# Two moves in an encoder kernel: when half of a weight is loaded, and how far the product with V runs behind

## The chip, the cores and the metric

The kernel runs on one core of one Trainium2 chip. The metric is device time in microseconds (us) for one execution, and lower is better. The engines are TensorE (PE in the rows, its weight loads PEld), VectorE (DVE), ScalarE (ACT), GpSimd (POOL) and SyncE (SP), which here only issues DMAs; each has its own instruction stream and meets the others through semaphores.

## The reference, cut to what matters

An encoder of two layers runs for two requests with the same weights: a short one of 512 tokens and a long one of 1024, both 1024 wide. A layer is

```python
h = rms_norm(x, g_norm) * (1 + scale) + shift
q_lat, kv_lat, k_rope, z_a, q_b, k_b, v_b, z_b = split(h @ w_in)
# group A: 8 heads, queries from rms_norm(q_lat) @ w_uq, keys and values from rms_norm(kv_lat) @ w_ukv, rotary part of 32
# group B: 8 heads over 2 key heads, queries and keys normalised, rotated by row and column
s = einsum('qd,sd->qs', q, k) * scale          # for each of the 16 heads
p = softmax(s)                                 # over all tokens, no mask
o = einsum('qs,sd->qd', p, v)
y = concat(o_a * silu(z_a), o_b * silu(z_b))
x = x + gate * (y @ w_out)
```

After two layers a final `rms_norm` gives the output of each request. Inputs and outputs are float32.

## The kernel before

The kernel runs four instances q in this order: q = 0 is the short request in layer 0, q = 1 the long one in layer 0, q = 2 the short one in layer 1, q = 3 the long one in layer 1. `short` in the code is true for q = 0 and q = 2 (`2 * S <= SMAX`). The change's name counts from one: "the second request" is q = 1.

An instance has two stages. In its **key stage** (`key_step`) the tiles of 128 tokens are normalised, transposed and multiplied with the key and value part of `w_in`, and keys and values of all tokens are left in SBUF. For q > 0 the transposed rows are also split into a high and a low float16 part and stored to DRAM (`keep_h`, line 513); at the end of the stage `load_h` (line 631) loads those of tile 0 again, and the first query products begin. The query part of `w_in`, also split into float16 parts, is the tile `Wq_parts`, eight blocks k of 896 KB each. For q = 1 and q = 3 it is resident or loaded elsewhere; for q = 2 all eight blocks are loaded by `load_parts` (line 534) in the key stage, after the second tile's rows were stored.

In its **tile stage** the queries run tile by tile: 4 tiles for a short instance, 8 for a long one. A tile has sixteen **steps** h, one for each head. For a short instance PE does in step h, in this order (`tile` of the tensor block):

- `turn(h)`: transposes the probabilities of head h, four 128x128 blocks (line 811). It needs the exponential of h.
- the side products that stand before the bar in the tables `FINISH`, `GATE_A`, `OWN` and `PREPARE`
- `scores(h + 2)`: the scores of the head after next, 512 columns (line 829). It needs the exponential of h, which frees the bank.
- `mix(h - 1)`: the product of the probabilities of head h - 1 with V, 12 small matmuls (line 1063). It waits until VectorE has written the low half of these probabilities (`pt_low`); for heads 0 and 8 also until VectorE has emptied the accumulator bank of the eight heads before (`y_ready`).
- the side products after the bar, among them z_a and z_b (the gates), q_lat, q_b, q_up (queries of the next tile) and out0, out1 (the output product of the tile before), of which the larger come in two halves /0 and /1

VectorE does in step h: the results of the side products before the bar, `row_max(h + 2)` (lines 1499, 1502), the low half of the probabilities of h (`move_pt`, line 1515) after ScalarE's high half (line 1806), in steps 8 and 0 the emptying of the accumulator bank (`outputs`, line 1541), and then the results of the side products after the bar. `outputs(0, i)` stands in step 8, `outputs(1, i - 1)` in step 0 of the following tile. ScalarE does the exponential of h + 1 (line 1794) and the high half of h (line 1806); for the gates it does a tanh first (line 1770), which VectorE waits for (line 1448). The copy of the transposed q_lat, on which `q_up0` waits, is line 1451 and follows `outputs(0, i)` in step 8.

The transposed probabilities of a short instance lie in `PT`, where two heads have room: `pt` gives head h the half h % 2.

A long instance turns every other head by a DMA transpose (`turn_rows`, line 735) out of `hT[:, 1]`, called `p_rows`. ScalarE writes the next head's rows there (line 1800) only when the transpose before has landed, VectorE adds the low half (line 1522), and SP issues the next transpose. All DMAs are issued by SP, in the order of its program. `h_stored` counts the stores of the rows, `w_parts_loaded` the blocks of `Wq_parts`, `next_stored` the stores of layer 1's parts, which q = 1 makes during its tiles.

Of the kernel before, what the change touches and what calls it, by code (L numbers as in the profile page):

```python
# [26 lines left out]
P = 128  # L27
# [5 lines left out]
HEADS = 8  # L33
# [34 lines left out]
FINISH = [{2: "y_b^T |", 11: "| out0/0", 12: "out0/1 |", 13: "| out1/0", 14: "out1/1 |"},  # L68
# [54 lines left out]
def encoder(nc, x_prompt, x_sample, c_prompt, c_sample, w_ada, b_ada, g_norm, w_in, g_qa, w_uq,  # L123
# [22 lines left out]
    with ExitStack() as ctx:  # L146
# [65 lines left out]
        p_rows = hT[:, 1, :, :].rearrange("p k n -> p (k n)").bitcast(F16)  # L212
        junk = sb("junk", [P, D + MIX + 2 * KVR], BF16)
# [179 lines left out]
        def pt(h, S, a, c):  # L393

            if 2 * S <= SMAX:
                return PT[:, a, c + h % 2 * S // P:, :]
            return (PT, PT_next)[h % 2][:, a, c:, :]
# [84 lines left out]

        block = ctx.enter_context(nc.Block())
# [3 lines left out]
        def _(sp):  # L487
# [34 lines left out]
            def load_parts(t):  # L522

                if t == 0 and q == 1:
                    for j in (-2, -1):
                        sp.wait_ge(s[f"w_stored{j % 2}"], w_stored(0, len(W_CHUNKS) + j))
                if t == 0 and q == 2:
                    for j in (0, 1):
                        sp.wait_ge(s[f"next_stored{j}"], 16 * len(HALF_CHUNKS) // 2)
                for k in (2 * t, 2 * t + 1):  # L530
                    if k < KD and q == 3:
                        continue
                    if k < KD:
                        sp.dma_start(Wq_parts[:, k, :], w_kept[l][:, k, :]).then_inc(s["w_parts_loaded"], 16)
                    elif r and k < 2 * KD - 2:
                        sp.dma_start(Wout[:, k - KD, :], w_out[l][(k - KD) * P:(k - KD + 1) * P, :]).then_inc(s["wout_loaded"], 16)

# [77 lines left out]
            for q, (l, r) in enumerate(inst):  # L615
# [30 lines left out]
                if q == 2:  # L646
                    for t in range(KD // 2):
                        load_parts(t)
                        if t == 0:
# [106 lines left out]
                def tile(i, first, last):  # L756
                    for h, names in enumerate(completed(first, last, q == 0, r)):
                        if by_rows(q, i, h):
                            turn_rows(h, i)
                        if last and h == 5 and q + 1 < len(inst):  # L760
                            first_rows(q + 1)
                        if last and h == (2 * HEADS - 2 if r else 5) and q + 1 < len(inst):
# [45 lines left out]
        def _(pe):  # L808
# [59 lines left out]
            for q, (l, r) in enumerate(inst):  # L868
# [198 lines left out]
                def tile(i, first, last):  # L1067
                    for h, (before_mix, after_mix) in enumerate(slots(first, last, q == 0, r)):
# [15 lines left out]
                        if (short or h % 2 == 0) and (h or not first):  # L1084
                            mix(h - 1, i)
# [4 lines left out]
                    if last:  # L1090
                        if not short:
                            mix(2 * HEADS - 2, i)
# [19 lines left out]
        def _(dve):  # L1112
# [114 lines left out]
            for q, (l, r) in enumerate(inst):  # L1227
# [323 lines left out]
                def tile(i, first, last):  # L1551
                    for h, names in enumerate(completed(first, last, q == 0, r)):
# [25 lines left out]
                        if h == HEADS:  # L1578
                            outputs(0, i)
                        if h == 0 and not first:  # L1580
# [541 lines left out]
```

## Time and profile before

| what | value |
|---|---|
| median of 3 runs | 2188.68 us (2180.15 to 2189.11) |
| the profiled execution | 2188.22 us |
| its span, first to last instruction | 2186.4 us |
| mean granted clock of TensorE | 0.97 of full speed |
| busy: PE, PEld, DVE, ACT, POOL | 89%, 53%, 71%, 50%, 39% |
| share of the chain that ended last: PE, DVE, DMA, ACT, POOL | 54%, 18%, 13%, 5%, 4% |
| DMA: blocks of `Wq_parts` | 16 issues of 896 KB, 7.5 us to landing (median) |
| DMA: rows loaded again (`hT<-h_transposed`) | 24 issues, 4.3 us (median) |
| DMA: rows stored (`h_transposed<-parts`) | 20 issues, 2.9 us (median) |

A busy share is an average over all stages. The chain that ended last is followed back from the last instruction: each piece is what released the next one. A wait row names the engine and line that waited, and the engine and line that released it. In a timeline a square bracket gives the idle time of the engine just before the instruction and what ended it. Pauses below 0.15 us carry no bracket.

### The profile page before, as it was taken

The page shows a single profiled execution, that of the slowest core. Times are in us where ns is not written, and L with a number is a line of the kernel's source. Part 1 is how long each engine was busy: PE and PEld are TensorE (multiplying, and loading weights), DVE is VectorE, ACT ScalarE, POOL GpSimd, SP SyncE. Part 2 cuts the span into 40 slices and gives each one's busy share as a digit, 9 for nine tenths or more (in the row PEclk, how much of TensorE's full clock was granted, in tenths as well). Part 3 has the DMA queues.
Part 4 walks back from the last instruction along what each step waited for, and adds up shares of the span by engine and source line. Part 5 has one row for each costly group of instructions (what it writes and reads, how often), then busy time and mean ns, then how long its engine had stood idle before and what let it go on. Part 6 is the DMA issues. An engine that isn't in the chain of part 4 may idle for free.

```text
span 2186.4 us, 41193 instructions
## 1 busy us (share of the span) xinstructions
PE 1943.8 (89%) x16202; PEld 1166.8 (53%) x16202; DVE 1561.6 (71%) x2582; ACT 1096.6 (50%) x2266; POOL 847.6 (39%) x1344
## 2 busy tenths in 40 slices
PE   4889998897899999899888888889789999999987
PEld 1445554464555565555554555546455555556553
DVE  4568656486988888888755665658688777777774
ACT  1234345263755556566632544536376555555553
POOL 0663340197522332243126732419752333234220
PEclk7999999999999999999998899999999999999998
DMA  9812134461455655656455001134234443434443
GB/s 330 330 49 71 66 103 170 151 246 47 78 135 137 145 126 136 152 139 146 94 171 225 21 30 39 49 128 155 58 69 98 94 72 78 97 79 83 83 88 78
DMA packets 345237, 253.79 MB, mean 116 GB/s; under 512 B 270058, under 2 KB 296784, under 8 KB 345044
## 3 DMA queue, kind: packets, MB, share of 16 engines
q1 hardware_dynamic: 345046, 251.16, 42.6%
q8 instruction: 130, 2.13, 0.4%
q14 instruction: 61, 0.50, 0.1%
HBM read 142.04 MB, written 39.88 MB: 83 GB/s over the span
## 4 chain that ended last, share of the span: by engine, by line
PE 54%; DVE 18%; DMA 13%; ACT 5%; POOL 4%; issue 4%; SPq 2%; DVEq 0%; ACTq 0%; POOLq 0%
PE psum L829 19%; PE psum L820 8%; PE psum L822 8%; PE psum L821 8%; DMA region<-hT 8%; PE psum L811 6%; PE psum L1063 5%; DVE nmax L1499 3%; DMA hT<-h_transposed 3%; POOL region L1871 2%; DVE hT L1522 2%; DVE region L1515 2%; SPq L735 1%; ACT region L1794 1%; DVE region L1448 1%
## 5 line engine op out<-in xcount | busy, mean ns | idle before, releaser
L1499 DVE TENSOR_REDUCE nmax<-psum 128x1 f32<-128x1024 f32 (+1 forms) x384 | 398.6, 1038 | 15.2 <-PE psum L829 13.9
L811 PE MATMUL psum<-ident,region 128*128 128x128 f32 (+2 forms) x2200 | 314.1, 281 | 71.8 <-DVE region L1462 19.0
L811 PEld LDWEIGHTS psum<-ident,region 128*128 128x128 f32 (+2 forms) x2200 | 248.0, 141 | 118.9 <-issue 55.2
L1871 POOL TENSOR_TENSOR region<-region,rope_sb 128x64 f32<-128x64 f32 (+3 forms) x384 | 173.4, 472 | 274.4 <-DVE region L1453 264.3
L829 PE MATMUL psum<-KTa,region 96*128 96x512 f16 x960 | 245.7, 388 | 21.0 <-ACT xn L1794 14.7
L820 PE MATMUL psum<-Wq,hT 128*128 128x512 f16 (+1 forms) x640 | 229.0, 358 | 23.6 <-DMA hT<-h_transposed 14.0
L1806 ACT ACTIVATE PT_next<-psum 128x512 f16<-128x512 f32 x256 | 139.8, 591 | 182.1 <-PE psum L811 181.7
L821 PE MATMUL psum<-Wq,hT 128*128 128x512 f16 (+1 forms) x640 | 228.1, 356 | 0.0
L822 PE MATMUL psum<-Wq,hT 128*128 128x512 f16 (+1 forms) x640 | 227.9, 356 | 0.0
L829 PE MATMUL psum<-KTb,region 128*128 128x512 f16 x640 | 171.6, 383 | 14.6 <-ACT xn L1794 9.2
L1515 DVE TENSOR_TENSOR PT_next<-psum,PT_next 128x512 f16<-128x512 f32 x256 | 164.2, 682 | 20.7 <-ACT PT_next L1806 20.5
L1871 POOL TENSOR_TENSOR scalars<-scalars 128x1 f32<-128x1 f32 x40 | 8.8, 244 | 433.2 <-ACT region L1794 433.2
L1794 ACT ACTIVATE region<-psum,nmax,scalars 128x1024 f32<-128x1024 f32 (+1 forms) x128 | 126.1, 986 | 92.2 <-DVE nmax L1502 92.0
L1794 ACT ACTIVATE region<-psum,nmax,unscale 128x1024 f32<-128x1024 f32 (+1 forms) x128 | 125.8, 983 | 84.7 <-DVE nmax L1502 84.3
L1522 DVE TENSOR_TENSOR hT<-xn,hT 128x1024 f16<-128x1024 f32 x112 | 145.4, 1298 | 29.0 <-ACT hT L1800 27.9
L1800 ACT ACTIVATE hT<-xn 128x1024 f16<-128x1024 f32 x112 | 118.4, 1057 | 91.5 <-DMA region<-hT 90.5
L829 PEld LDWEIGHTS psum<-KTa,region 96*128 96x128 f16 x960 | 92.3, 99 | 120.6 <-ACT xn L1794 20.5
L829 PE MATMUL psum<-region,hT 128*128 128x416 f32 x384 | 144.3, 530 | 12.4 <-DVE Vb L1372 9.6
L1635 ACT ACTIVATE junk<-region 128x64 bf16<-128x64 f32 (+3 forms) x300 | 87.2, 296 | 117.6 <-DVE region L1399 49.3
L1884 POOL TENSOR_TENSOR rinv<-stat,eps 128x1 f32<-128x1 f32 (+1 forms) x96 | 32.8, 341 | 250.9 <-ACT junk L1635 249.6
L820 PE MATMUL psum<-Wout,region 128*128 128x512 f16 x320 | 123.2, 385 | 2.1 <-DVE region L1468 1.6
L821 PE MATMUL psum<-Wout,region 128*128 128x512 f16 x320 | 122.9, 384 | 0.0
(216 smaller groups left out, 3895.4 us busy)
## 6 DMA issues: line engine op xcount, KB each, us to landing
Wq<-w_in_parts SPq DMA_DIRECT2D x16, 896.0 KB, 7.5
hT<-h_transposed SPq DMA_DIRECT2D x24, 512.0 KB, 4.3
Va<-in_w_ada SPq DMA_DIRECT2D x12, 1024.0 KB, 5.8
h_transposed<-parts SPq DMA_DIRECT2D x20, 512.0 KB, 2.9
Wout<-in_w_out SPq DMA_DIRECT2D x4, 2048.0 KB, 12.2
Wout<-in_w_out SPq DMA_DIRECT2D x16, 512.0 KB, 4.7
w_in_parts<-parts SPq DMA_DIRECT2D x14, 512.0 KB, 2.9
parts<-in_w_in SPq DMA_DIRECT2D x14, 512.0 KB, 4.5
```

Source lines behind the costliest of these rows:

```text
L811: return nc.tensor.transpose(out, in_, ident[0:n, 0:n])
L820: nc.tensor.matmul(out, rows[:, 0, k, :], high(k), start=k == 0, stop=False)
L821: nc.tensor.matmul(out, rows[:, 0, k, :], low(k), start=False, stop=False)
L822: last = nc.tensor.matmul(out, rows[:, 1, k, :], high(k), start=False, stop=k == KD - 1)
L829: last = nc.tensor.matmul(out, lhsTs[k], rhss[k], start=k == 0, stop=k == n - 1)
L1499: last = nc.vector.reduce_max(nmax[:, h:h + 1], scores_buf(h, S), AX_X, negate=True)
L1515: nc.vector.tensor_tensor(pt(h, S, 1, 4 * c)[:, 0:4, :], psum[:, turn_bank(S, h, c), :].rearrange("p (c n) -> p c n", c=4), pt(h, S, 0, 4 ...
L1522: nc.vector.tensor_tensor(p_rows[:, S:2 * S], probs_buf(h, S, i == NT - 1), p_rows[:, 0:S], ALU.subtract).then_inc(s["p_low"], 1)
L1794: nc.scalar.activation(probs_buf(h, S, i == NT - 1), scores_buf(h, S), ACT.Exp, bias=nmax[:, h:h + 1], scale=scale, accum_out=sums[:, h:h ...
L1800: nc.scalar.activation(p_rows[:, 0:S], probs_buf(h, S, i == NT - 1), ACT.Copy).then_inc(s["p_high"], 1)
L1806: nc.scalar.activation(pt(h, S, 0, 4 * c)[:, 0:4, :], psum[:, turn_bank(S, h, c), :].rearrange("p (c n) -> p c n", c=4), ACT.Copy).then_in ...
L1871: mul = lambda out, a, b: nc.gpsimd.tensor_tensor(out, a, b, ALU.mult)
```

## The change

- In q = 0 and q = 2 the product with V comes one head later: step h does `mix(h - 2)` instead of `mix(h - 1)`; the last tile does the last two heads after its last step. Four heads of transposed probabilities now have room: heads 2 and 3 of every four lie in `PT_third`, a view of `hT[:, 1]`.
- `outputs(0, i)` of a short instance moves from VectorE's step 8 to step 9, `outputs(1, i - 1)` from step 0 to step 1.
- The side product `y_b^T` of the short instances moves, on PE, from ahead of the scores to behind the product with V in step 2; on VectorE its result moves accordingly behind `row_max` and `move_pt`.
- Blocks 0 to 3 of layer 1's `Wq_parts` are loaded in the last tile of q = 1, in steps 6, 8, 10 and 12, each right behind that step's `turn_rows`. Blocks 4 to 7 are loaded where all eight were.

```diff
-FINISH = [{2: "y_b^T |", 11: "| out0/0", 12: "out0/1 |", 13: "| out1/0", 14: "out1/1 |"},
+FINISH = [{2: "| y_b^T", 11: "| out0/0", 12: "out0/1 |", 13: "| out1/0", 14: "out1/1 |"},
...
+        PT_third = p_rows.rearrange("p (a c n) -> p a c n", a=2, c=SMAX // P)
...
             if 2 * S <= SMAX:
-                return PT[:, a, c + h % 2 * S // P:, :]
+                return (PT, PT_third)[h // 2 % 2][:, a, c + h % 2 * S // P:, :]
...
+        EARLY_PARTS = [6, 8, 10, 12]
...
-                if t == 0 and q == 2:
-                    for j in (0, 1):
-                        sp.wait_ge(s[f"next_stored{j}"], 16 * len(HALF_CHUNKS) // 2)
...
+            def load_next_part(k):
+
+                if k == 0:
+                    for j in (0, 1):
+                        sp.wait_ge(s[f"next_stored{j}"], 16 * len(HALF_CHUNKS) // 2)
+                sp.dma_start(Wq_parts[:, k, :], w_kept[1][:, k, :]).then_inc(s["w_parts_loaded"], 16)
...
                 if q == 2:
-                    for t in range(KD // 2):
-                        load_parts(t)
-                        if t == 0:
+                    for t in range(len(EARLY_PARTS), KD):
+                        load_next_part(t)
+                        if t == len(EARLY_PARTS):
                             sp.dma_start(Wuq[:, :, :], w_uq[l].rearrange("(k p) n -> p k n", p=P)).then_inc(s["wuq_loaded"], 16)
...
+                        if q == 1 and last and h in EARLY_PARTS:
+                            load_next_part(EARLY_PARTS.index(h))
...
-                        if (short or h % 2 == 0) and (h or not first):
+                        if short and (h > 1 or not first):
+                            mix(h - 2, i)
+                        if not short and h % 2 == 0 and (h or not first):
                             mix(h - 1, i)
...
                     if last:
-                        if not short:
-                            mix(2 * HEADS - 2, i)
+                        mix(2 * HEADS - 2, i)
                         mix(2 * HEADS - 1, i)
...
-                        if h == HEADS:
+                        if h == HEADS + short:
                             outputs(0, i)
-                        if h == 0 and not first:
+                        if h == short and not first:
                             outputs(1, i - 1)
```

## Rows read from the trace of the kernel before

**Rows 1.** PE's waits in q = 0, 160 to 455 (us in total, times, longest us):

```profile
PE psum L1063 <- DVE region L1515: 12.2, 18, 1.4
PE psum L829 <- DVE region L1451: 5.3, 3, 1.8
```

**Rows 2.** PE's waits in q = 2, 1197 to 1465, the same columns:

```profile
PE psum L1063 <- DVE region L1515: 20.8, 25, 2.4
PE psum L829 <- DVE region L1451: 5.5, 3, 1.8
```

**Rows 3.** PE's timeline, third tile of q = 2 (start us, us, engine line operation):

```profile
1330.61 0.81 PE L829 MATMUL psum<-KTa,region 96*128 96x512 f16 x3
...
1334.52 0.52 PE L1063 MATMUL psum<-Va,region 128*128 128x64 f16 x12 [1.19 <-DVE region L1515]
...
1337.28 0.52 PE L1063 MATMUL psum<-Va,region 128*128 128x64 f16 x12 [0.90 <-DVE region L1515]
...
1347.61 0.52 PE L1063 MATMUL psum<-Va,region 128*128 128x64 f16 x12 [1.84 <-DVE region L1515]
1347.97 0.99 PE L811 MATMUL psum<-ident,region 128*128 128x128 f32 x4
...
1354.96 0.52 PE L1063 MATMUL psum<-Va,region 128*128 128x64 f16 x12 [0.38 <-DVE region L1515]
...
1370.58 0.52 PE L1063 MATMUL psum<-Vb,region 128*128 128x64 f16 x12 [0.41 <-DVE region L1515]
```

**Rows 4.** ScalarE's timeline in the same tile, exponentials of heads 3 and 6:

```profile
1333.90 0.78 ACT L1794 ACTIVATE region<-psum,nmax,scalars 128x512 f32<-128x512 f32 x1 [2.40 <-DVE nmax L1502]
...
1346.99 0.78 ACT L1794 ACTIVATE region<-psum,nmax,scalars 128x512 f32<-128x512 f32 x1 [2.84 <-DVE nmax L1502]
```

**Rows 5.** VectorE's timeline in the same tile, steps 1 and 8:

```profile
1331.61 0.69 DVE L1448 SCALAR_TENSOR_TENSOR region<-region,psum 128x512 f32<-128x512 f32 x1 [1.17 <-ACT region L1770]
...
1333.78 0.68 DVE L1515 TENSOR_TENSOR region<-psum,region 128x512 f16<-128x512 f32 x1
...
1363.25 0.68 DVE L1541 TENSOR_TENSOR region<-psum,region 128x512 f32<-128x512 f32 x1
1363.84 0.42 DVE L1451 COPY region<-psum 128x256 f32<-128x256 f32 x1
```

**Rows 6.** PE's timeline in q = 0, steps 3 and 11 of second and third tile:

```profile
197.54 0.52 PE L1063 MATMUL psum<-Va,region 128*128 128x64 f16 x12 [1.30 <-DVE region L1515]
...
270.64 0.52 PE L1063 MATMUL psum<-Va,region 128*128 128x64 f16 x12 [0.17 <-DVE region L1515]
...
306.41 0.52 PE L1063 MATMUL psum<-Vb,region 128*128 128x64 f16 x12 [0.97 <-DVE region L1515]
```

**Rows 7.** The chain that ended last, key stage of q = 2 (start, us, what):

```profile
1149.53 14.52 DMA h_transposed<-parts
1164.11 5.13 DMA hT<-h_transposed
```

**Rows 8.** SP's timeline in the same stage:

```profile
1140.23 1.20 SPq L534 DMA_DIRECT2D Wq<-w_in_parts  x2
...
1162.12 0.32 SPq L513 DMA_DIRECT2D h_transposed<-parts  x1
```

**Rows 9.** PE's timeline in the same stage:

```profile
1169.29 0.28 PE L820 MATMUL psum<-Wq,hT 128*128 128x256 f16 x1 [3.63 <-DMA hT<-h_transposed]
```

**Rows 10.** Stretches: start:end, length, busy of PE, PEld, DVE, ACT, POOL, PEclk, DMA share, GB/s:

```profile
1170.60:1174.00 3.40, 3.40 (x17) 2.33 (x15) 1.42 (x8) 0.07 (x1) 3.09 (x11) 0.50 1.03 420
1348.10:1351.50 3.40, 3.40 (x19) 2.56 (x17) 1.46 (x4) 1.60 (x4) 1.29 (x5) 0.50 0.00 0
```

**Rows 11.** Five DMA transposes of q = 1 with weight loads behind them, 635 to 672:

```profile
DMA to landing us min/median/max: 4.2/4.2/4.3
```

**Rows 12.** The chain in the last tile of q = 1:

```profile
1068.09 5.45 DMA region<-hT
...
1075.96 4.26 DMA region<-hT
```

## The prediction

> **What bounds the kernel now.** I read the chain of waits by stage first, then the waits of PE in the two short instances, then the timelines of PE, VectorE, ScalarE and SP side by side. PE leads the chain nearly everywhere, so a microsecond is worth something only where PE itself stood still, and only if nothing else stops it a moment later. In the tile stages of the short instances its largest wait by far is the one that the change attacks: the product with V waits for the low half of the probabilities, 12.2 us in 18 waits in q = 0 and 20.8 us in 25 waits in q = 2, 33.0 us in 43 waits [rows 1, 2]. The next is q_up0 behind the copy of q_lat^T, 5.3 and 5.5 us, three waits each [rows 1, 2]. In the key stage of q = 2 PE stands 3.63 us before the first query product, for the rows of tile 0 [rows 9]. These are the places where the two edits can act.
>
> **The product with V one head later.** Removing the wait on the low half removes time only where PE would not wait for something else before its next long piece of work. I sorted the 43 waits of [rows 1, 2] by step; one tile shows the pattern [rows 3].
>
> *Step 5* holds about 9.7 us of them (1.84 us in each of the last three tiles of q = 2). Without this wait PE reaches turn(6) at 1345.8 + 0.36 (1347.61 - 1.84, then an older product of 1347.97 - 1347.61 = 0.36 us [rows 3]). But turn(6) needs the exponential of head 6, which runs from 1346.99 for 0.78 us and a short accumulator read, to about 1347.9 [rows 4], and turn(6) began at 1347.97 [rows 3]. What sets that exponential is the gate z_b on VectorE, which no edit moves. PE waits at another instruction and starts turn(6) at the same time. Gain 0.
>
> *Steps 2 and 3* hold about 10.5 us (1.19 + 0.90 in this tile). Here the change adds a wait. `outputs(1, i - 1)` moves from step 0 behind `row_max` and `move_pt` of step 1, and mix(0) in step 2 needs it. The low half of head 1 is written from 1333.78 on; outputs follows after 0.6 us and takes 0.6 us (the spacing of 1363.25 and 1363.84) [rows 5], so mix(0) can start about 0.55 us later than mix(1) did at 1334.52 [rows 3]. Behind it on PE stand y_b^T and turn(3). y_b^T is four transposes, 0.99 us at half clock [rows 3], so 0.5 at full; it was hidden ahead of the scores and now lies behind the wait. From mix(1)'s end to mix(2)'s readiness PE needed 1337.28 - 0.90 - 1334.88 = 1.50 us [rows 3]. The half of z_b that follows therefore starts 0.55 + 0.5 = 1.05 us later, less the second wait that disappears: 0.90 here [rows 3], 1.30 and 0.17 in q = 0 [rows 6]. Third tiles lose (0.15; 0.88 in q = 0), second and last of q = 0 gain about 0.3. Over six tiles I take a loss of 0.5 us; the bounds are a gain of 2 (the wait of rows 3 ends as before, the second one goes) and a loss of 6 (1.05 in each tile).
>
> *The other steps* hold the remaining 12.8 us. Where a long side product follows (q_b in step 7, out0 in step 11, out1 in step 13, z_a in step 0), PE starts it as much earlier as it did not wait: 0.38 and 0.41 us in this tile [rows 3], 0.97 in q = 0 [rows 6]. The exponentials are far ahead there, as the long product before gave ScalarE and VectorE time. In the first tile of q = 2 and in the last tiles, steps without long side products follow each other, and VectorE's maxima and low halves set the pace; a wait removed comes back at the next turn. By step, about 7 us belong to the first kind. I take 7, with bounds 3 (only steps 7 and 11) and 12.8.
>
> *`outputs(0, i)` in step 9.* In step 8 VectorE runs it from 1363.25, and the copy of q_lat^T only from 1363.84 [rows 5]. PE waits for this copy in q_up0 (5.3 and 5.5 us [rows 1, 2]). The copy now comes 0.6 us earlier, in three tiles of each short instance: 6 x 0.6 = 3.6 us. mix(8) then waits for outputs in step 9, behind q_up0's copy, a maximum and a low half; PE meanwhile has q_up1 and scores, and by the same rows the two meet within 0.2 us. Bounds 2.4 and 4.
>
> *The end of each instance.* The transposes of y_a no longer stand behind mix(14)'s wait, so VectorE can copy them without a pause: 0.4 us twice, 0.8; bounds 0 and 1.
>
> Together -0.5 + 7 + 3.6 + 0.8 = 10.9 us. A third pair of probability buffers costs nothing: the same instructions write elsewhere.
>
> **Half of the blocks earlier.** In the key stage of q = 2 SP issues eight blocks from 1140.23 [rows 8], 7.3 MB, which at some 420 GB/s [rows 10] take over 17 us. The store of tile 2's rows, issued at 1149.53, lands 14.52 us later, and only then does SP issue the load of tile 0's rows, at 1164.11, which takes 5.13 [rows 7]. PE has been free since 1169.29 - 3.63 = 1165.66 [rows 9]. With four blocks less the store is done about 9 us earlier. Then the load waits for SP's own order: the last store is issued at 1162.12 [rows 8], when VectorE has split tile 3; this does not move. So the load goes at about 1162.5, 1.6 us earlier, and takes about 4.5 on a free DMA (median of the page 4.3). Gain 1.6 + 0.6 = 2.2 us; 1.4 us of the pause stay. Bounds: 0 if the store is still late, 3.6 if the whole pause goes.
>
> The moved DMAs go on SP's queue in the last tile of q = 1, each right behind a transpose. That stretch is bound by a loop of transpose, ScalarE's rows, VectorE's low half and the next transpose: 1068.09 to 1075.96, 6.7 to 7.9 us a round [rows 12]. A block is 0.92 MB, 2.2 us at 420 GB/s, so it is through before the next transpose moves data. Does it slow the transpose ahead of it? Five transposes of the same instance with weight loads close behind landed in 4.2 to 4.3 us, as the undisturbed ones do [rows 11]; one with a load of x behind it took 5.45 instead of 4.26 [rows 12]. I take 0; the other bound is 1.2 us for each of the two transposes (steps 6 and 8) whose round sets the end, 2.4. The Trainium skill (DMA: Bandwidth & Descriptors, "Two DMAs through the same engine are not ordered") says that descriptors of a queue start in order but are pipelined, and that nothing orders DMAs across the 16 engines; by this the block may overlap the end of the transpose, and the sum would be worse by that bound; rows 11 speak against it.
>
> **The clock.** In the key stage a stretch of 3.4 us at half clock, 1.2 instead of 2.4 GHz, followed PE's 3.63 us pause; in the third tile of q = 2 another followed the 1.84 us wait of step 5 [rows 3, 9, 10]. Each costs about 1.7 us, half of its length with PE busy. The first may vanish with the shorter pause (1.7 gained); the new pause of step 2, some 2.2 us in one piece in q = 2 instead of 1.19 and 0.90, may bring new ones (up to 3 x 1.7 = 5.1 lost). I take one of each, 0; bounds +5.1 and -5.1 (three stretches fewer). The Trainium skill (TensorE: Matmul & The Clock Gate, "What's actually happening") says that the lower level is the default and that activity releases it; by this a PE with less waiting should see fewer such stretches, 1.7 us less for each. No row here shows a tile with less waiting.
>
> **The sum.** 10.9 + 2.2 + 0 + 0 = 13.1 us off the profiled execution of 2188.22 us (span 2186.4), so 2175.1. The median of the runs lies 0.5 higher, 2188.68, which changes nothing at this precision; I predict 2175 us, 0.6% faster.
>
> **The rivals.**
> - *The waits are only a symptom.* VectorE and ScalarE set the pace in all steps, and the 7 us and the 0.8 come back at the exponentials. For it: step 5 is exactly that case. Against it: VectorE idles before the long side products end, and the copy of q_lat^T moves in any case. Gain 3.6 - 0.5 + 2.2 = 5.3: 2183.
> - *The early blocks gain nothing*, as the transposes of q = 1 lose what the key stage gains (2.2 against 2.4): 2177.8, about 2178. Rows 11 speak against it.
> - *More than forecast.* The bounds of the other steps and a clock that stays up: 12.8 + 3.6 + 2.2 + 3.4 = 22 us, 2167.
> - *Slower: the hand-over of the accumulator bank lands on PE.* Place: step 2 of the six later tiles. mix(0) waits for outputs, and y_b^T and turn(3) stand behind it. Price: 1.05 us a tile, and a low stretch of 1.7 us after each longer pause, 6 x 2.75 = 16.5, and the other steps give nothing. With 3.6 + 2.2 kept that is 16.5 - 5.8 = 10.7 slower: 2199. It decides if z_b starts later after z_a than the 1337.28 + 0.36 - 1330.61 = 7.0 us of before [rows 3], in q = 2 and in q = 0 alike. For it: the hand-over is surely later. Against it: the second wait vanishes at the same time, and q = 0 has shorter pauses there (1.30 and 0.17 [rows 6]).
>
> **How the numbers follow.** Forecast 0.45, symptom 0.22, blocks without gain 0.08, more 0.15, slower 0.10. The forecast's own range is 2170 to 2181. What a measurement of this kernel can tell from no change is about 0.5%, 10.9 us: faster is below 2177.7, slower above 2199.6. Faster: all of "more", most of the forecast (0.37) and half of the blocks' case (0.04), 0.56. Slower: the last rival lies at the edge, 0.07. The rest, 0.37, is within. The range runs from 2164 to 2189: it leaves out the slower case and the ends of "more", 2 in 10.
>
> **What would show it.** In the profile after: no more waits of the product with V on the low half outside the first steps; new waits of turn on the exponential in step 5 and of mix(0) on outputs (line 1541) in step 2; the pause of q_up0 shorter by 0.6; the load of tile 0's rows issued near the last store, and PE's pause before it near 1.4 us; transposes of q = 1's last tile at 4.3. The prediction is wrong if the long side products don't start earlier relative to each other, if the transposes take over 5 us, or if q = 2 shows more stretches at half clock than before.

## The result and the profile after

| | before | after |
|---|---|---|
| median, 12 runs each | 2180.72 us (2177.87 to 2189.11) | 2159.3 us (2149.51 to 2178.0) |
| ratio | | 0.9912 [0.9891, 0.9933] |
| profiled execution | 2188.22 us | 2154.11 us |

The changed kernel is 21.4 us faster by the medians, 19 by the ratio (15 to 24 by its interval). I had forecast 2175 us, 13.1 less than the profiled execution, and 2164 to 2189 as the range: the direction was right, the size too small, and the time lies below the range. The two profiled executions are 34.1 us apart, more than the medians. Their span and mean granted clock (before, then after):

```profile
core 0: 2186.4 us, clock 0.970
```
```profile
core 0: 2152.3 us, clock 0.980
```

PE's waits in the tile stages of q = 0 (125 to 404) and q = 2 (1186 to 1418) of after, to be read beside [rows 1, 2] (us in total, times, longest):

```profile
PE psum L820 <- ACT region L1804: 12.4, 12, 2.7
PE psum L1072 <- DVE region L1551: 5.2, 5, 1.4
PE psum L838 <- DVE region L1461: 3.5, 3, 1.2
...
PE psum L838 <- DVE region L1480: 1.1, 2, 0.6
...
PE psum L820 <- ACT region L1804: 15.3, 12, 2.4
PE psum L1072 <- DVE region L1551: 7.4, 4, 2.2
PE psum L838 <- DVE region L1461: 3.7, 3, 1.2
```

The same two kinds of wait in before, q = 0 (122 to 403) and q = 2 (1199 to 1446), whose rows are not in [rows 1, 2]:

```profile
PE psum L811 <- ACT region L1794: 4.6, 4, 2.1
PE psum L1063 <- DVE region L1541: 1.8, 1, 1.8
...
PE psum L811 <- ACT region L1794: 3.3, 3, 1.4
PE psum L1063 <- DVE region L1541: 1.8, 1, 1.8
```

The 33 us of waits on the low half are gone but for 0.4 us. (Rows 1 begin at 160, inside the first tile; over the whole tile stage q = 0 had 15.3 us in 21 waits, which makes 36.1 us in both.) In their place stand waits of the transposes for the exponential (L1804), 27.7 us where before had 7.9, and of the product with V for the emptied bank (L1551), 12.6 where before had 3.6. q_up0's wait for the copy (L1461, once L1451) is shorter by 0.6 us each time, and z_b in q = 0 has a new wait of 1.1 us in two places, for the copy of y_b^T (L1480). These waits together went from 58.4 to 49.0 us: three quarters of the waiting that was removed came back under another name. The waits on L1804, L1551 and L1461 are what the prediction asked the profile to show. The third tile of q = 2, PE, which answers [rows 3]:

```profile
1306.69 0.81 PE L838 MATMUL psum<-KTa,region 96*128 96x512 f16 x3
...
1311.20 0.52 PE L1072 MATMUL psum<-Va,region 128*128 128x64 f16 x12 [2.22 <-DVE region L1551]
...
1313.96 0.39 PE L829 MATMUL psum<-Wq,hT 128*128 128x512 f16 x1
...
1321.93 0.51 PE L1072 MATMUL psum<-Va,hT 128*128 128x64 f16 x12
1324.24 0.65 PE L820 MATMUL psum<-ident,region 128*128 128x128 f32 x4 [1.79 <-ACT region L1804]
```

The bank's emptying on VectorE and the maximum of head 6, which stand behind these two pauses, in the same tile (answers [rows 4, 5]):

```profile
1310.46 0.68 DVE L1551 TENSOR_TENSOR region<-psum,region 128x512 f32<-128x512 f32 x1
...
1320.59 0.69 DVE L1458 SCALAR_TENSOR_TENSOR region<-region,psum 128x512 f32<-128x512 f32 x1 [4.64 <-ACT region L1780]
...
1322.35 0.68 DVE L1509 TENSOR_REDUCE nmax<-psum 128x1 f32<-128x512 f32 x1
```

Two pauses of before, 1.19 and 0.90 us, have become one of 2.22, and z_b starts 1313.96 - 1306.69 = 7.27 us after the scores that follow z_a, instead of 7.03. The pause of step 5 has changed its name (exponential instead of low half) and kept its size, 1.79 for 1.84.

In the key stage of q = 2, SP and then PE (answer [rows 7 to 9]):

```profile
1154.22 0.32 SPq L516 DMA_DIRECT2D h_transposed<-parts  x1
1154.64 0.38 SPq L638 DMA_DIRECT2D hT<-h_transposed  x1
```
```profile
1159.06 0.28 PE L829 MATMUL psum<-Wq,hT 128*128 128x256 f16 x1 [1.30 <-DMA hT<-h_transposed]
```

The load of tile 0's rows is now issued 0.42 us behind the last store, as forecast, and PE pauses 1.30 us there (3.63 before; forecast 1.4).

### The profile page after: what moved, and what is told of

It reads as the page before. It is cut to its first block, busy times and chain, and to the rows that moved or that the text cites. A ratio compares the mean times of both kernels' runs of the same rounds, so it can differ in the third digit from the quotient of the medians.

```text
span 2152.3 us, 41193 instructions
## 1 busy us (share of the span) xinstructions
PE 1924.3 (89%) x16202; PEld 1163.6 (54%) x16202; DVE 1559.4 (72%) x2582; ACT 1096.9 (51%) x2266; POOL 853.7 (40%) x1344
## 4 chain that ended last, share of the span: by engine, by line
PE 57%; DVE 17%; DMA 12%; ACT 6%; issue 3%; POOL 3%; SPq 1%; DVEq 0%; ACTq 0%; POOLq 0%
PE psum L838 21%; DMA region<-hT 9%; PE psum L829 8%; PE psum L830 8%; PE psum L831 8%; PE psum L820 7%; PE psum L1072 5%; DVE nmax L1509 3%; DVE hT L1532 2%; POOL region L1881 2%; DMA hT<-h_transposed 1%; ACT region L1804 1%; ACT hT L1810 1%; DVE region L1458 1%; ACT region L1780 1%
## 5 line engine op out<-in xcount | busy, mean ns | idle before, releaser
L838 PE MATMUL psum<-KTa,region 96*128 96x512 f16 x960 | 241.0, 382 | 20.9 <-ACT xn L1804 14.7
L1804 ACT ACTIVATE region<-psum,nmax,scalars 128x1024 f32<-128x1024 f32 (+1 forms) x128 | 126.2, 986 | 93.8 <-DVE nmax L1512 93.5
L1804 ACT ACTIVATE region<-psum,nmax,unscale 128x1024 f32<-128x1024 f32 (+1 forms) x128 | 125.9, 984 | 77.8 <-DVE nmax L1512 77.0
L838 PE MATMUL psum<-region,hT 128*128 128x416 f32 x384 | 147.8, 541 | 13.1 <-DVE Vb L1382 10.4
L829 PE MATMUL psum<-Wout,region 128*128 128x512 f16 x320 | 122.4, 382 | 2.1 <-DVE region L1478 1.6
L1458 DVE SCALAR_TENSOR_TENSOR region<-region,psum 128x512 f32<-128x512 f32 x48 | 33.0, 688 | 125.8 <-ACT region L1780 125.8
```

Source lines behind the costliest of these rows:

```text
L829: nc.tensor.matmul(out, rows[:, 0, k, :], high(k), start=k == 0, stop=False)
L838: last = nc.tensor.matmul(out, lhsTs[k], rhss[k], start=k == 0, stop=k == n - 1)
L1804: nc.scalar.activation(probs_buf(h, S, i == NT - 1), scores_buf(h, S), ACT.Exp, bias=nmax[:, h:h + 1], scale=scale, accum_out=sums[:, h:h ...
```

## The experiments

The ratios are to runs of the kernel before on the same chip. One auxiliary number appears throughout: span times mean granted clock, averaged over the runs of a kernel. It is the span with half of every stretch at half clock taken off. It takes off too much where PE did not set the pace in such a stretch, so it is a guide to the split between clock and work, not a clean split. Before: span 2179.7, clock 0.9750, product 2125.1 (74 runs, their median time 2181.9). After: 2158.2, 0.9773, 2109.3 (18 runs). Where I give a cost at half clock of a trace, it is half of PE's busy time inside its stretches at half clock. It can be more than the time that was lost: the first tile of q = 1 (from its first exponential to that of the next tile) took 66.4 us in `a_alone` with a cost of 1.7 and 66.4 in `b_alone` with a cost of 3.1, so the further half clock there cost nothing.

**The same two kernels again.** No edit.

> The kernel before, unchanged, for a second trace. Theory 'clock': in the two profiled executions, time at half clock costs 55 us before and 37 us after (half of PE's busy time inside these stretches), so 19 of the 34 us between the traces are the clock; a second trace of before should again cost 50 to 58 us. Rival 'chance': the first trace of before happened to have more stretches than usual; then this one costs 40 to 45 us, its span is near 2176, and the change itself is worth only its pauses, 14 us or less.

> The changed kernel, unchanged, for a second trace. Theory 'clock': about 37 us at half clock again, ratio near 0.990. Rival 'chance': 45 us or more, span near 2165, and the clock differs as much between two traces of one kernel as between the two kernels.

Before again: 1.0005 [0.9984, 1.0026], the second trace with span 2182.5 and a cost of 47 us at half clock. After again: 0.9905 [0.9880, 0.9929], 36 us. Neither theory alone: the first trace of before (55 us) had more half clock than the second, and a difference of about 11 us remains.

**Each part alone.**

```diff
# b_alone
-        EARLY_PARTS = [6, 8, 10, 12]
+        EARLY_PARTS = []
```
`a_alone` is the kernel before with `load_next_part` and its four calls.

> Only the product with V two heads behind; all eight blocks in the key stage of q = 2. Theory 'clock': PE's pauses in the tiles of q = 0 and q = 2 are 8 us shorter as in the trace of after, and the stretches at half clock in the tiles of q = 2 go (some 10 us there): ratio 0.991 to 0.994, three quarters or more of the whole change. Rival 'early blocks': the greater part comes from the key stage, whose DMA is relieved, and this kernel gives no more than 5 to 8 us, ratio 0.997. The prediction's own terms for this part: 10.9 us, 0.995.

> Only the four early blocks. Theory 'clock' and the prediction agree on the pause before the first query product (2.2 us less); the trace of after adds about 3 us less at half clock in this stage: 2 to 5 us, ratio 0.998. Rival 'early blocks': 10 us or more, ratio 0.995 or less. Transposes in the last tile of q = 1 land in 4.2 to 4.3 us by the prediction, 5 or more by its bound.

B alone (the product two heads behind): 0.9908 [0.9887, 0.9929], the whole change. A alone (the early blocks): 0.9977 [0.9959, 0.9996], but nothing on top of B (0.9908 without, 0.9905 with). By span times clock A is worth 1.4 us on before and 0.9 on B. Its own key stage gained what was forecast: with the blocks PE's pause is 1.29 us (a_alone) and 1.30 (after), without them 3.78 (before again) and 3.73 (b_alone). That A's times differ from this, 5 us alone and nothing on top of B, goes with the clock by this reckoning; chance isn't excluded, as the interval of A alone begins at 1 us. Transposes in the last tile of q = 1 landed in 5.59 and 4.25 us where blocks were near (`a_alone`), in 6.09 and 4.24 without any (before again).

What B does to work can be read in one tile that ran wholly at full clock with either code. The second tile of q = 2, a_alone (whose tiles are those of before), then after (start:end, length, busy PE, PEld, DVE, ACT, POOL, PEclk, DMA share, GB/s):

```profile
1249.75:1313.55 63.80, 55.73 (x460) 33.34 (x459) 40.19 (x74) 29.00 (x74) 25.47 (x35) 1.00 0.08 26
```
```profile
1237.43:1298.52 61.09, 55.01 (x459) 33.93 (x458) 40.51 (x74) 28.79 (x74) 28.58 (x38) 1.00 0.08 27
```

And ScalarE's exponentials of heads 9, 10, 11, 13, 14 and of the next tile's head 0 in it, in the same order of kernels:

```profile
1282.30 0.77 ACT L1802 ACTIVATE region<-psum,nmax,unscale 128x512 f32<-128x512 f32 x1
1289.08 0.78 ACT L1802 ACTIVATE region<-psum,nmax,unscale 128x512 f32<-128x512 f32 x1 [3.63 <-DVE nmax L1510]
1293.73 0.78 ACT L1802 ACTIVATE region<-psum,nmax,unscale 128x512 f32<-128x512 f32 x1 [2.35 <-DVE nmax L1510]
...
1297.72 0.78 ACT L1802 ACTIVATE region<-psum,nmax,unscale 128x512 f32<-128x512 f32 x1
1304.89 0.76 ACT L1802 ACTIVATE region<-psum,nmax,unscale 128x512 f32<-128x512 f32 x1
...
1313.55 0.76 ACT L1802 ACTIVATE region<-psum,nmax,scalars 128x512 f32<-128x512 f32 x1
```
```profile
1269.37 0.77 ACT L1804 ACTIVATE region<-psum,nmax,unscale 128x512 f32<-128x512 f32 x1
1275.60 0.78 ACT L1804 ACTIVATE region<-psum,nmax,unscale 128x512 f32<-128x512 f32 x1 [3.63 <-DVE nmax L1512]
1279.65 0.78 ACT L1804 ACTIVATE region<-psum,nmax,unscale 128x512 f32<-128x512 f32 x1 [1.74 <-DVE nmax L1512]
...
1283.64 0.78 ACT L1804 ACTIVATE region<-psum,nmax,unscale 128x512 f32<-128x512 f32 x1
1290.22 0.76 ACT L1804 ACTIVATE region<-psum,nmax,unscale 128x512 f32<-128x512 f32 x1
...
1298.52 0.76 ACT L1804 ACTIVATE region<-psum,nmax,scalars 128x512 f32<-128x512 f32 x1
```

Differences of neighbours give the gain by step. Behind q_b (head 9 to 10): 6.78 to 6.23, 0.55. Behind the copy of q_lat^T (10 to 11): 4.65 to 4.05, 0.60. Heads 11 to 13: nothing. Behind out1 (13 to 14): 7.17 to 6.58, 0.59. To the next tile: 8.66 to 8.30, 0.36. Together 2.10 of the 2.71; the rest, 0.6, lies before head 9, in steps 2 to 6. In the second and third tile of q = 0 the greater part lies behind out1 as well: heads 13 to 14 take 7.23 and 9.33 us instead of 8.91 and 11.08, while heads 11 to 12, in step 11 with out0, take 0.60 and 0.46 us longer.

**The move of `outputs(0)` alone**, in the kernel before:

```diff
-                        if h == HEADS:
+                        if h == HEADS and not short:
                             outputs(0, i)
...
                             side(name, owner(name, i))
+                        if h == HEADS and short:
+                            outputs(0, i)
```

> The kernel before, with one move: in step 8 of the short instances VectorE copies q_lat^T first and empties the accumulator bank behind it. By the prediction's term q_up0's pause falls by 0.6 us in six tiles, 3.6 us in all (2.4 to 4), ratio 0.9984; mix(8) may wait for the bank instead. By 'clock' a pause of 1.2 instead of 1.84 us also brings fewer stretches, 3 in the tiles of q = 2 at most, 5 us more. Rival 'symptom': the time comes back at the exponentials, 0.

0.9979 [0.9961, 0.9997]. The second tile of q = 0 takes 73.62 us instead of 74.22 (before), at full clock in both; that is the 0.6 of the term, and heads 10 to 11 are the only place where it arises. It does not come back at the exponentials.

**Why step 5 gave nothing.** In the changed kernel, the gate z_b behind the maximum:

```diff
-                            for name in names[:early]:
-                                side(name, owner(name, i))
+                            late = names[:early] == ["z_b"]
+                            if not late:
+                                for name in names[:early]:
+                                    side(name, owner(name, i))
                             next_max(h, i, last)
                             move_pt(h, i)
+                            if late:
+                                for name in names[:early]:
+                                    side(name, owner(name, i))
```

> The changed kernel; in step 4 of the short instances VectorE takes the maximum of head 6 and the low half of head 4 ahead of the gate z_b. It tests why step 5's 9.7 us gave nothing: by the prediction the exponential of head 6 is set by that gate. In the trace of after the scores of head 6 are there at 1320.2 and their maximum starts at 1322.35, so the exponential and turn(6) can come up to 1.8 us earlier: the pause of 1.79 us goes in three tiles of q = 2, 2.4 in the first, and about 1 in each of two or three tiles of q = 0: 7 to 10 us, ratio to before 0.986 to 0.987. Rival 'symptom': another exponential (head 7) takes its place, 0 to 2 us, ratio 0.9900.

0.9866 [0.9844, 0.9888], median 2150.76 us: 8 to 9 us faster than the changed kernel, the best of all versions; span times clock falls by 7. In the third tile of q = 2, VectorE and PE:

```profile
1318.46 0.69 DVE L1509 TENSOR_REDUCE nmax<-psum 128x1 f32<-128x512 f32 x1 [5.08 <-PE psum L838]
```
```profile
1319.96 0.51 PE L1072 MATMUL psum<-Va,hT 128*128 128x64 f16 x12
1320.36 0.66 PE L820 MATMUL psum<-ident,region 128*128 128x128 f32 x4
```

The maximum of head 6 waits only for its scores now, and turn(6) follows the product of head 3 without a pause. The gate was indeed what set step 5; the wait on the low half had only hidden it. But not all of the pause is won: in the second tile of q = 2, at full clock in both, the exponential of head 6 comes 1.91 us sooner after that of head 5 and that of head 7 then 1.75 later after it, and the tile takes 60.30 us instead of 61.09.

**The new wait in step 2.** `outs_early` puts `outputs(1, i - 1)` ahead of the maximum in step 1; `max_first` treats all second halves as z_b above and puts `outputs(1, i - 1)` behind the maximum.

```diff
# outs_early
+                            if h == 1 and not first:
+                                outputs(1, i - 1)
                             next_max(h, i, last)
...
# max_first
+                            late = before_mix and before_mix[0][-2:] == "/1"
...
```

> The changed kernel, with outputs(1, i - 1) put ahead of the maximum in VectorE's step 1. It shortens the new wait of mix(0), 2.22 us in q = 2 and 1.41 in q = 0. If that wait alone holds z_b back (the prediction's step 2), z_b starts 1.2 us earlier in six tiles: 7 us, ratio to before 0.987. If the exponential of head 3, which then comes 0.6 us later, takes its place at turn(3), z_b gains 0.5 us a tile or nothing: 0 to 3 us, ratio 0.989 to 0.9905.

> The changed kernel; in every step of a short instance whose side product ahead of the bar is a second half (z_a, z_b, q_b, out0, out1), VectorE takes the maximum and the low half first and the result of the side product behind them; in step 1 outputs(1, i - 1) stands right behind the maximum. Beside the gain of the gate z_b alone, mix(0) no longer waits until 1311.20 for a bank that can be emptied at about 1309, with the exponential of head 3 earlier too: 1.5 us a tile, six tiles: 14 to 18 us off after, ratio to before 0.982 to 0.985. Rival: the late gates hold up the products that need their banks or their sums, and it gives no more than the gate z_b alone, 0.986 or worse.

`outs_early`: 0.9914 [0.9896, 0.9932], no gain. The exponential of head 3 comes 0.6 us later and takes the wait's place: in the third tile of q = 2 mix(0) waits 0.78 instead of 2.22 us, and turn(3) then 0.76 for that exponential. `max_first`: 0.9893 [0.9868, 0.9918], worse than z_b alone (on the same chip its runs take 2153.8 to 2161.9 us, those of z_b alone 2147.8 to 2153.8). mix(0) waits only 0.16 us, but z_b then waits 2.03 for the copy of y_b^T (L1478), which now stands on VectorE behind the late gate z_a (L1458), a maximum and a low half:

```profile
1315.38 0.52 PE L1072 MATMUL psum<-Va,region 128*128 128x64 f16 x12 [0.16 <-DVE region L1551]
...
1320.06 0.39 PE L829 MATMUL psum<-Wq,hT 128*128 128x512 f16 x1 [2.03 <-DVE region L1478]
```
```profile
1315.84 0.68 DVE L1458 SCALAR_TENSOR_TENSOR region<-region,psum 128x512 f32<-128x512 f32 x1
...
1319.31 0.69 DVE L1478 TENSOR_TENSOR region<-psum,region 128x512 f16<-128x512 f32 x1
```

**Filling the pauses.** Matmuls into a bank that a short instance leaves unused, in PE's pauses; nothing reads their result. `after_pad` does the same in the changed kernel.

```diff
# before_pad, q = 2
+                nc.tensor.matmul(psum[:, 1, :], ident16[:, :], KTb[:, 0, 0, 0:BANK], start=True, stop=True)
...
+                PAUSES = {2: 4, 3: 3, 5: 7}     # ahead of mix
...
+                        if q == 2 and h == 9 and not last:
+                            pad(7)
...
```

> The kernel before, with matmuls that nobody reads (one 128x128 by 128x512 product each, into a bank that a short instance leaves unused) put into PE's pauses in the tiles of q = 2: 4 ahead of the product with V in step 2, 3 in step 3, 7 in step 5, 7 ahead of q_up0 in step 9. No wait becomes shorter by it. Theory 'clock' (a pause of PE calls the half clock, whatever it waits for): the stretches at half clock in these tiles, which cost 11.5, 8.3 and 4.9 us in three traces with the product one head behind, shrink to 3 us or less; 5 us faster, ratio 0.9975, mean clock up by 0.002. Rival (the waits themselves, not the idle PE, make the difference between the kernels): clock cost as before, 5 to 11 us, and the time the same or up to 3 us longer where a filling outlasts its wait.

> The changed kernel with the same kind of filling in the pauses that it has left: ahead of mix(0) in step 2 (8 in q = 2, 5 in q = 0), ahead of turn(6) in q = 2 (9 in the first tile, 6 in the others), 12 after the last product with V of each instance. Theory 'clock': of some 36 us at half clock the 1.7 us in the first tile of q = 2 and up to 1.7 at the end of each instance go, 4 to 8 us, ratio to before 0.987 to 0.989. Rival: no fewer stretches, ratio 0.9905 or worse.

Second and third tile of q = 2, before and then `before_pad`:

```profile
1256.73:1322.18 65.45, 57.39 (x460) 34.20 (x459) 40.17 (x74) 28.97 (x73) 25.53 (x35) 0.97 0.07 25
1322.18:1387.23 65.05, 58.21 (x476) 35.09 (x474) 37.69 (x73) 27.84 (x73) 22.73 (x33) 0.97 0.10 33
```
```profile
1258.76:1322.54 63.78, 61.21 (x496) 36.27 (x494) 40.16 (x74) 28.98 (x73) 25.53 (x35) 1.00 0.08 26
1322.54:1385.92 63.38, 61.09 (x497) 36.21 (x495) 37.69 (x73) 27.84 (x74) 22.72 (x33) 1.00 0.10 34
```

These two tiles come out as hoped: full clock, 1.7 us shorter each, with nothing that PE waits for coming sooner. That is the price of one stretch in them, read directly. The last tile doesn't: to its last exponential it takes 46.93 us in either trace, with a stretch of 3.4 us at half clock in before and none in `before_pad`. But the whole is 1.0011 [0.9998, 1.0024], though the mean clock rose from 0.975 to 0.978; and `after_pad` is 0.9898 [0.9875, 0.9921], not told apart from after, at 0.982. So a higher granted clock is not by itself a shorter time. In one place a reason can be seen: with `after_pad` no half clock lies ahead of PE's pause at the start of q = 3, and the pause is 6.0 us instead of 4.3, as if PE only arrived earlier and waited longer. Where the gain of `before_pad` went isn't settled; its trace had more half clock in the key stage of q = 2 (8.9 us of cost against 6.4 and 3.3), where nothing was filled, and its tile stage of q = 3 (first to last exponential) took 577.1 us without any half clock, 576.2 in before again with 3.4 us of cost.

**Does the tile code decide, or the moment?**

```diff
# mix3_late: in step 5 no mix; in step 6, behind turn(6)
+                        if short and h == 6:
+                            mix(3, i)
...
# a_eight
+        EARLY_PARTS = [5, 6, 7, 8, 9, 10, 12, 14]
...
# before_shift, after_shift: 8 matmuls whose result nothing reads
+                        if q == 2 and i == 0 and h == 4:
+                            pad(8)
```

> The changed kernel; in step 5 of the short instances the product of head 3 with V stands behind turn(6) instead of ahead of it, so that PE's pause for the exponential lies where the wait on the low half lay in the kernel before, with the 12 small products behind it, and is 2.15 us long. Work alone: 0.35 us a tile later, 7 tiles, 2 to 3 us slower than after, ratio 0.992. Theory 'place of the pause': it is why 10 of 12 such pauses with the product one head behind were followed by half clock and none of 12 with it two behind; then stretches of 1.7 us come back in the tiles of q = 2, 5 us more, 0.994. Rival 'length of the tile': the stretches stay away as in after.

> The changed kernel with all eight blocks in the last tile of q = 1 (steps 5 to 10, 12 and 14) and none in the key stage. By the prediction the load of tile 0's rows is bound by SP's last store and not by the blocks once four are gone, so PE's pause before the first query product stays near 1.4 us and the time is that of after, ratio 0.9905; the transposes of the last tile land as before. Rival 'early blocks': each block fewer in the key stage frees more; the pause goes altogether, 1.5 to 3 us less, 0.9890. Rival on the other side: with a block behind every step the transposes take over 5 us, up to 6 us more, 0.993.

> The kernel before with 8 matmuls that nobody reads (1.7 us) ahead of turn(4) in the first tile of q = 2, where PE sets the pace. The code of the three later tiles is that of before; they only start 1.7 us later. Theory 'tile' (one head behind brings the stretches at half clock, two heads don't): these three tiles cost 1.4 to 3.4 us at half clock each, as in four traces with the product one head behind. Theory 'start' (whether a pause is followed by half clock hangs on when it comes, not on the code around it): the stretches move, and one or more of these tiles have none. Time by work alone: 1.7 us more, ratio 1.0008.

> The changed kernel with the same 8 matmuls in the same place. Theory 'tile': second and third tile of q = 2 without any half clock and 61.1 to 61.2 us long, as in four traces of this tile code, ratio 0.9915. Theory 'start': one or more of the later tiles show one or two stretches and are 63 to 64.5 us long, as the second tile was in the run with eight early blocks; then the mean clock can fall to that of before and the ratio rise to 0.993 to 0.996.

`mix3_late` 0.9923 [0.9896, 0.9950], `a_eight` 0.9930 [0.9903, 0.9958], `before_shift` 0.9995 [0.9974, 1.0016], `after_shift` 0.9879 [0.9858, 0.9899]. (Of the twelve pauses of step 5 that the first expectation counts with the product two heads behind, three were followed by half clock, not none: the pause of 2.38 us in the first tile of q = 2, in each of the three traces, with the stretch 0.9 to 1.2 us behind it.) The second tile of q = 2 in `mix3_late`, `a_eight`, `after_shift`, with the third of `a_eight` behind it; the last two kernels run there the code of after, which had PEclk 1.00 and 61.09:

```profile
1240.86:1305.22 64.36, 58.04 (x459) 35.97 (x458) 40.51 (x74) 28.99 (x73) 28.62 (x38) 0.95 0.08 26
```
```profile
1243.47:1307.59 64.12, 58.14 (x459) 35.61 (x458) 40.52 (x74) 28.89 (x74) 28.62 (x38) 0.95 0.08 26
1307.59:1368.82 61.23, 55.87 (x476) 34.78 (x474) 37.54 (x73) 27.84 (x74) 22.73 (x33) 1.00 0.11 35
```
```profile
1237.16:1299.62 62.46, 56.48 (x459) 35.02 (x458) 40.62 (x74) 29.02 (x74) 28.63 (x38) 0.97 0.08 26
```

The same instructions with the same two pauses of 2.22 and 1.79 us take 61.1, 62.5 or 64.1 us, as none, one or both pauses are followed by 3.4 us at half clock. So the tile code alone doesn't decide. Whether the time of its start does, or chance from one execution to the next, these traces can't tell, as each shifted kernel has one. The code seems to count too: over the last three tiles of q = 2 the code of before lost 5.1, 6.6, 3.2 and 5.0 us at half clock (before twice, A alone, `before_shift`), that of after 0, 0, 0, 3.4 and 3.4 (after twice, B alone, `after_shift`, `a_eight`). `mix3_late` lost 10.2 there, as 'place of the pause' has it; but its profiled execution was the slowest of its six, and its time is not told apart from that of after, so this theory stays open. `a_eight` also shows the other price: the third transpose of its last tile of q = 1 with blocks close by landed in 5.25 us, where eight other traces have 4.24 or 4.25 (the second, 6.04, is no more than the 6.09 of before again without any block), while PE's pause in the key stage only went from 1.30 to 1.07.

> The version with the gate z_b behind the maximum, without the early blocks. The early blocks are worth 1.6 to 2.4 us of work by the traces with and without them: this version is that much slower than the one with them, ratio to before 0.9875. Rival 'start': they shift the tiles of q = 2 by 3 us, which changes the half clock by more than they are worth: 0.984 or 0.991 as it falls.

The version with the late gate and without early blocks: 0.9900 [0.9876, 0.9924], 2158.58 us, against 2150.76 (0.9866 [0.9844, 0.9888]) with them. Span times clock differs by 1.1 us; the rest goes with the clock, 0.975 against 0.978. The two intervals overlap, so how much the early blocks are worth here isn't shown.

## Why the prediction was too small

**The base.** I took the sum off the one profiled execution, 2188.22, and said that the median changed nothing. The median was then one of three runs; over 74 it is 2181.9. That alone makes 6.3 of the 15.7 us between 2175 and 2159.3. The mean clock of 0.970 in the profile is beside 0.975 over the runs: this execution had more half clock than usual. (The rival of the early blocks comes to 2177.5 from this base, not 2177.8.)

**The clock.** Here the step failed that I put at "one of each, 0; bounds +5.1 and -5.1". The cost at half clock is 55 us in the first trace of before and 47 in the second, 37 and 36 in those of after. The change was worth 21.5 us of span (2179.7 - 2158.2), not 13.1. By span times clock 15.8 of them are work (2125.1 - 2109.3), 2.7 more than forecast, and some 6 are clock, where I had 0. With the 6.3 of the base that accounts for the miss but for 1 us, which lies in the runs that are averaged.

Two places show where the clock's part lies. In the last three tiles of q = 2 the cost went from 3.2 to 6.6 us to none in the three traces each of before, A alone and of after, B alone. From the last exponential of q = 0 to the first of q = 1, an interval with PE's pause at the end of the instance in it, 138.9 to 139.9 us with a cost of 4.3 to 4.5 became 134.4 to 135.5 with 0 to 1.9 in the same traces; but `zb_later`, also two heads behind, has 138.7 and 5.2 there. That the 6 us are all time is not shown, as filled pauses raised the clock without a shorter time.

I had priced a stretch rightly for the middle tiles of q = 2, 1.7 us, and expected that a longer single pause (2.2 us) would bring new ones; in after none of these pauses was followed by one in the later tiles of q = 2. The bounds should have come from how much such stretches differ between executions of one kernel, and a single trace does not tell that. The Trainium skill (TensorE: Matmul & The Clock Gate, "What's actually happening") has activity releasing the higher level; the filled tiles agree (PEclk 0.97 to 1.00). But 61.1 and 64.1 us for one and the same code with the same pauses show that the length of the pauses alone does not set the number of stretches.

**The work, term by term.**

| term | forecast | shown |
|---|---|---|
| step 5 | 0 | the same pause, 1.79 for 1.84; set by the gate z_b (`zb_later`) |
| steps 2 and 3, six tiles | 0.5 lost | z_b later by 0, 0.24 and 0.25 in q = 2, by 0.23, 0.69 and 0.23 in q = 0: 1.6 lost |
| copy of q_lat^T | 3.6, 0.6 a tile | 0.60 a tile, alone and in the change |
| other steps | 7 | q_b 0.55, out1 0.59, z_a 0.36 in the second tile of q = 2; out0 nothing |
| end of each instance | 0.8 | PE's pause there 3.45 to 3.12 us in q = 0, 3.28 to 2.92 in q = 2 |
| early blocks | 2.2, pause 1.4 left | 0.9 to 1.4 by span times clock; pause 1.30 |
| transposes of q = 1 | 0 | 4.2 to 5.6 us with four blocks, 4.2 to 6.1 without |

In the main the work held, with two places mis-sized. In steps 2 and 3 the loss was 1.6 us and not 0.5, in part by a wait that I had not counted: in two tiles of q = 0 z_b waits 0.51 and 0.58 us for the copy of y_b^T, whose transposes now come later. And in step 11 I counted on out0 (0.97 us in q = 0), while the gain stood in step 13 with out1 instead. In all, the product with V gives 15 us by span times clock (2125.1 to 2110.2, B alone), 10.9 forecast; while the tiles themselves give less: at full clock with both codes 2.71 and 2.15 us in the second and third tile of q = 2 (63.80 to 61.09; 63.38 of `before_pad` to 61.23), 1.79 and 1.40 in those of q = 0 (74.22 to 72.43, 74.21 to 72.81), 8 in four tiles. With the first and last tiles, from which the cost at half clock has to be taken off, it is 10.6 us from first to last exponential, and 12.8 if the end of the instance up to the transposes of y_a is taken in (three traces of either code). That is about the forecast; the rest of the 15 us is not shown to be work.

**The rivals.** "The waits are only a symptom" is true of step 5 and step 11 and of most of the waiting time, but not of q_b, out1 and z_a. "Slower" did happen at its place: the distance is 7.27, over the 7.0 that I named as the point of decision, and z_b is later in five of the six tiles. But it cost 0.23 to 0.69 us and not 1.05 a tile, since the second wait disappeared at the same time, and in after it brought no half clock. "More than forecast", 2167, is the one nearest to the result. Its 22 us are the size that the change had (21.5), but that is in part luck: of its parts it was the clock (3.4, some 6 shown) and not the waits (12.8) that was larger than forecast.

**DMA.** The Trainium skill (DMA: Bandwidth & Descriptors, "Two DMAs through the same engine are not ordered") would let a block overlap the end of a transpose. With four blocks no transpose was slower than the slowest without any; with eight, one took 5.25 us where eight other traces have 4.24 or 4.25; it was issued at 1085.6 while the block issued at 1081.3 was under way for 7.7 us. "Transposes over 5 us" was no sign of an error in any case: one of the kernel before, at 1082.6, took 5.18 us with no load behind it. And a block took 4.7 to 5.3 us from issue to landing there (after), not the 2.2 that I had taken from 420 GB/s.

## What to carry to other kernels

Before a wait is priced, find what ends second; in step 5 that was a gate two instructions ahead on VectorE, and moving it was worth more than a third of the whole change. Take the sum off the median of many runs, and look whether the profiled execution's mean clock is that of the others. Where PE pauses for about two microseconds many times, leave the clock a range of 10 us in 2200 either way: two versions 1 us apart in span times clock were 8 us apart in their medians.

## What the runs showed of the hardware

Pauses of the same length (2.22 and 1.79 us) in the same code were followed by 3.4 us at half clock in some executions and not in others, and a tile took 61.1, 62.5 or 64.1 us accordingly. Filling them brought full clock and 1.7 us in each of two tiles, but over the whole kernel a higher mean clock (0.978 and 0.982) without a shorter time. Nor did more half clock always cost time: the first tile of q = 1 took 66.4 us with 1.7 and with 3.1 us of it by the reckoning above. What decides from one execution to the next is open.
